# A fourth sample-state buffer, per-step spills of turned results, and a sample tile with features on the partitions, in a hybrid mLSTM and pooling layer

## The edit

In each step sample states rotate over four buffers, and a state is loaded one step earlier than before. The turned results of a step go to one of three buffers of 128 columns and are stored in each step; before, two buffers of 512 columns were stored every fourth step. DRAM's ysp gets a layout in pieces of 128 tokens, so yTs is read in pieces of 1 KB for each partition, where they were 4 KB. For the sample tile, q, o and z are computed with the features on the partitions and the 64 sample tokens as columns; o and z share one PSUM bank. Its gate is then applied by VectorE when the turned result is copied out, no longer by ScalarE before the turn. On ScalarE the tanh of o comes ahead of the second half of the casts in each step, and in step 16 v and the transposed keys ahead of all casts. VectorE evacuates the next head's sample q ahead of the first half of the state update of step 16.

```diff
-        pj(("o", h, 0), "A", ("o", h))
-        pj(("z", h, 0), "A", ("z", h))
+        pj(("oz", h), "A", ("o", h), ("z", h))
...
     def head_tile_E(h):            # TensorE
-            for fc in range(4):
-                for kc in range(8):
-                    ins = e.matmul(out=b[:, 128 * fc:128 * fc + 128], lhsT=w[:, kc, fc * 128:(fc + 1) * 128], rhs=hnT[:, kc, SEQ:SEQ + 128], start=(kc == 0), stop=(kc == 7))
+        def columns_E(what, h, b, c0):
+            w = weights((what, h))
+            for fc in range(4):
+                for kc in range(8):
+                    ins = e.matmul(out=sixteens(b[:, c0 + 64 * fc:c0 + 64 * fc + 64]), lhsT=w[:, kc, fc * 128:(fc + 1) * 128], rhs=normed(kc, 4), start=(kc == 0), stop=(kc == 7))
+            return ins
+            columns_E("q", h, bank(("q", h, 4, 0)), 0).then_inc(pe_pj, 1)
             tokens("k", h, 0)
+            tokens("v", h, 0)
             if h > 0:
                 chunk_update(h - 1, 16, 2)
-            tokens("v", h, 0)
             k_transpose(h, 0)
-            tokens("o", h, 0)
             scores(h, 0)
...
-            tokens("z", h, 0)
+            b = bank(("oz", h))
+            columns_E("o", h, b, 0)
+            columns_E("z", h, b, 256).then_inc(pe_pj, 1)
...
     def head_chunk(h, c):          # ScalarE
             if c < 16:
                 keys(h, c)
+            else:
+                copy_out(("v", h, c), vt[c % 2][:, :], func=AF.Copy)
+                k_out(h, c)
             if c > 1:
                 gate_norm(h, c - 1)
                 cast(h, c, 0)
                 cast(h, c, 1)
-            copy_out(("v", h, c), vt[c % 2][:, :], func=AF.Copy)
-            k_out(h, c)
+            if c < 16:
+                copy_out(("v", h, c), vt[c % 2][:, :], func=AF.Copy)
+                k_out(h, c)
...
-            if c < 16:
-                cast(h, c, 2)
-                cast(h, c, 3)
...
             copy_out(("o", h, c), to[:, :], func=AF.Tanh, scale=0.5)
-            if c == 16:
-                cast(h, c, 2)
-                cast(h, c, 3)
+            cast(h, c, 2)
+            cast(h, c, 3)
...
     # VectorE
+        def y_gate_E(h):
+            e.wait_ge(pool_GE, h + 1)
+            if h > 0:
+                e.wait_ge(yspE_out, 16 * h)
+            e.wait_ge(pe_tp, tp_done(("y", h, 0)))
+            for mc in range(4):
+                ins = e.scalar_tensor_tensor(out=sixteens(yTE[:, mc, :]), in0=quarters(TP[:, 512 + mc * 128:640 + mc * 128]), scalar=hm[:, 4 * h + mc:4 * h + mc + 1],
+                                             in1=sixteens(GET[h % 2][:, 64 * mc:64 * mc + 64]), op0=ALU.mult, op1=ALU.mult)
+            ins.then_inc(tp_read, 1)
         def head_tail(h):
+            chunk_state(h, 16, 0)
             y_norm(h, 16)
             chunk_state(h, 16, 2)
...
-            chunk_state(h, c, 0)
+            if c < 16:
+                chunk_state(h, c, 0)
...
     # SyncE
+    NSC = 4
+        def y_spill(h, c):
+            k = CH(h, c) - 1
+            e.wait_ge(tp_read, tp_done(("y", h, c)))
+            e.dma_start(out=ysp[(c - 1) // 4, h, (c - 1) % 4], in_=yTb[k % 3][:]).then_inc(ysp_out[k % 3], 16)
...
-                e.dma_start(out=yTs[:, 4 * h:4 * h + 4, :], in_=ysp[g, h]).then_inc(yTs_in, 16)
+                e.dma_start(out=yTs[:, h], in_=ysp.ap()[g, h].rearrange("t p m x -> p t m x")).then_inc(yTs_in, 16)
...
-                if c in (5, 9, 13):
-                    y_spill(h, c // 4 - 1)
+                if c > 1:
+                    y_spill(h, c - 1)
...
-                if CH(h, c) + 1 < 16 * NH:
-                    state_in(CH(h, c) + 1)
+                if CH(h, c) + 2 < 16 * NH:
+                    state_in(CH(h, c) + 2)
```

More of the change, by code:

```diff
@@ L163, in build @@
     m_s = dout("m_s", [4, 16])
-    ysp = nc.dram_tensor("ysp", [4, NH, 128, 4, 512], BF16, kind="Internal")
+    ysp = nc.dram_tensor("ysp", [4, NH, 4, 128, 4, 128], BF16, kind="Internal")
     yspE = nc.dram_tensor("yspE", [NH, 128, 4, 64], BF16, kind="Internal")
@@ L271, in build @@
     qT = [keep("qT%d" % i, [128, 4, 512], BF16) for i in range(2)]
-    qTE = keep("qTE", [128, 4, 128], BF16)
     kw = [keep("kw%d" % i, [128, 512], BF16) for i in range(2)]
@@ L281, in build @@
     SWT = keep("SWT", [128, 128], BF16)
-    yTb = [keep("yTb%d" % i, [128, 4, 512], BF16) for i in range(2)]
     kwE = keep("kwE", [128, 512], BF16)
@@ L285, in build @@
     kTE = keep("kTE", [128, 4, 128], BF16)
-    GE = keep("GE", [128, 512])
+    GET = [keep("GET%d" % i, [128, 256]) for i in range(2)]
     SWTE = keep("SWTE", [128, 128], BF16)
@@ L289, in build @@
     vmeta = keep("vmeta", [128, 512], BF16)
+    qTE = keep("qTE", [128, 4, 128], BF16)
+    yTE = keep("yTE", [128, 4, 64], BF16)
+    assert place[0] <= free0 + 33792, place[0] - free0
+    place[0] = free0 + 33792
+    css_low = keep("Css3", [128, 4, 512])
     QM = keep("QM", [128, 4, 4, 128], BF16)
-    yTE = keep("yTE", [128, 4, 64], BF16)
-    assert place[0] <= free0 + 46912, place[0] - free0
+    assert place[0] <= free0 + 46912
     place[0] = free0 + 46912
@@ L296, in build @@
     Cbf = keep("Cbf", [128, 4, 512], BF16)
-    NSC = 3
+    NSC = 4
     offs_css = place[0]
-    Css = [keep("Css%d" % i, [128, 4, 512]) for i in range(NSC)]
+    Css = [keep("Css%d" % i, [128, 4, 512]) for i in range(NSC - 1)] + [css_low]
     Csb = [keep("Csb%d" % i, [128, 4, 512], BF16) for i in range(2)]
@@ L316, in build @@
     ypS = keep("ypS", [128, 8, 512], BF16)
-    yTs = keep("yTs", [128, 16, 512], BF16)
+    yTs = keep("yTs", [128, NH, 4, 4, 128], BF16)
     assert place[0] <= 229376, place[0]
@@ L320, in build @@
     xr += [keep("xr%d" % i, [128, D]) for i in range(2, 4)]
+    place[0] = place_cb
+    yTb = [keep("yTb%d" % i, [128, 4, 128], BF16) for i in range(3)]
+    assert place[0] <= place_cb + 2 * HOLE
     place[0] = place_cb
@@ L546, in build @@
     Cp_out = [sem("Cp_out%d" % i) for i in range(2)]
-    ysp_out = [sem("ysp_out%d" % i) for i in range(2)]
+    ysp_out = [sem("ysp_out%d" % i) for i in range(3)]
     yspE_out, yTs_in, ypS_in, m_out, nTs_out, nTp_out, pools_copy, pools_out, poolp_out = (
@@ L552, in build @@
         sem("pe_" + n) for n in ("tp", "pj", "wcol", "decb", "S", "nd", "num", "snum", "cu"))
-    act_sq, act_tp, act_pj, act_lf, act_dec, act_w, act_thr, act_GR, act_GRE, act_af, act_sqy, act_vm, act_vmeta, act_cb, act_ef = (
-        sem("act_" + n) for n in ("sq", "tp", "pj", "lf", "dec", "w", "thr", "GR", "GRE", "af", "sqy", "vm", "vmeta", "cb", "ef"))
+    act_sq, act_pj, act_lf, act_dec, act_w, act_thr, act_GR, act_af, act_sqy, act_vm, act_vmeta, act_cb, act_ef = (
+        sem("act_" + n) for n in ("sq", "pj", "lf", "dec", "w", "thr", "GR", "af", "sqy", "vm", "vmeta", "cb", "ef"))
     dve_nfb, dve_xn, dve_dec, dve_w, dve_thr, dve_DM, dve_decb, dve_wcol, dve_nbS, dve_mnew, dve_mask, dve_cu, dve_nb, dve_den, dve_var, dve_varE, dve_yln, dve_ylnE = (
         sem("dve_" + n) for n in ("nfb", "xn", "dec", "w", "thr", "DM", "decb", "wcol", "nbS", "mnew", "mask", "cu", "nb", "den", "var", "varE", "yln", "ylnE"))
+    tp_read = sem("tp_read")
     dve_pj, dve_u, dve_y = (sem("dve_" + n) for n in ("pj", "u", "y"))
@@ L582, in tp_bank @@
             if tp_use[key] > 0:
-                e.wait_ge(act_tp, tp_use[key])
+                e.wait_ge(tp_read, tp_use[key])
         def tokens(what, h, t):
@@ L701, in scores @@
         def scores(h, c):
-            e.wait_ge(act_tp, tp_done(("k", h, c)))
+            e.wait_ge(tp_read, tp_done(("k", h, c)))
             if c == 0:
@@ L755, in sample_num, with head_tile_E @@
             ins.then_inc(pe_snum, 1)
-        def head_tile_E(h):
-            b = bank(("q", h, 4, 0))
-            w = weights(("q", h))
+        def columns_E(what, h, b, c0):
+            w = weights((what, h))
             for fc in range(4):
                 for kc in range(8):
-                    ins = e.matmul(out=b[:, 128 * fc:128 * fc + 128], lhsT=w[:, kc, fc * 128:(fc + 1) * 128], rhs=hnT[:, kc, SEQ:SEQ + 128], start=(kc == 0), stop=(kc == 7))
-            ins.then_inc(pe_pj, 1)
+                    ins = e.matmul(out=sixteens(b[:, c0 + 64 * fc:c0 + 64 * fc + 64]), lhsT=w[:, kc, fc * 128:(fc + 1) * 128], rhs=normed(kc, 4), start=(kc == 0), stop=(kc == 7))
+            return ins
+        def head_tile_E(h):
+            columns_E("q", h, bank(("q", h, 4, 0)), 0).then_inc(pe_pj, 1)
             tokens("k", h, 0)
+            tokens("v", h, 0)
             if h > 0:
                 chunk_update(h - 1, 16, 2)
-            tokens("v", h, 0)
             k_transpose(h, 0)
-            tokens("o", h, 0)
             scores(h, 0)
@@ L872, in tile_inputs @@
             w = weights(("a", 0))
-            e.wait_ge(act_tp, tp_done(("x", t)))
+            e.wait_ge(tp_read, tp_done(("x", t)))
             for dc in range(4):
@@ L883, in inputs_of_pool @@
                 x_transpose(t)
-            e.wait_ge(act_tp, tp_done(("x", 0)))
```

(83 more changed lines are left out.)

4 lines of the change are left out of this document (removed).

## What the kernel has to compute

```python
hn = rmsnorm(x, norm_g)
proj = jnp.einsum('btd,dn->btn', hn, w_in)                 # 1024 -> 14344
a_pool, z_pool, q, k, v, o, z_m, i_pre, f_pre, g_pool, g_mlstm = split_projection(proj)
y_pool = multiscale_pool(pool_buf, a_pool, pos0, w_pool, pool_scale) * jax.nn.silu(z_pool)
...
# mlstm, one chunk
s = jnp.einsum('bhtd,bhsd->bhts', q, k) * w_intra
num = jnp.einsum('bhts,bhsv->bhtv', s, v) + w_inter[..., None] * jnp.einsum('bhtd,bhdv->bhtv', q, C)
den = jnp.sum(s, axis=-1) + w_inter * jnp.einsum('bhtd,bhd->bht', q, n)
h = num / jnp.maximum(jnp.abs(den), jnp.exp(-m_t))[..., None]
C_new = decay[..., None, None] * C + jnp.einsum('bhsd,bhsv->bhdv', kw, v)
...
h = ((h - mu) * lax.rsqrt(var + EPS)).reshape(B, T, MLSTM_WIDTH) * mh_norm_g
y_mlstm = jax.nn.sigmoid(o) * h * jax.nn.silu(z_m)
u = (jax.nn.sigmoid(g_pool) * jnp.einsum('btp,pd->btd', y_pool, w_branch_pool)
     + jax.nn.sigmoid(g_mlstm) * jnp.einsum('btm,md->btd', y_mlstm, w_branch_mlstm))
x_out = x + jnp.einsum('btd,de->bte', u, w_out)            # then a final rmsnorm
```

## Where the time went without the edit

| what | before |
|---|---|
| time, three runs | 1402.24, 1486.17, 1582.91 us |
| the profiled execution's own time | 1403.31 us |
| its span, slowest core | 1401.7 us (the others from 1390.6) |
| TensorE busy | 1348.6 us (96%) |
| VectorE, ScalarE, GpSimd busy | 762.6, 665.8, 435.1 us |
| head stages, TensorE idle for VectorE's QM, in all | 1.7 us |
| chain of waits: TensorE, DMA, VectorE | 85%, 5%, 3% |
| DMA | 246.50 MB, 176 GB/s |
| load of one sample state, issue to landing | 10.9 us (median of 64) |
| yTs from ysp, 512 KB, issue to landing | 7.3 us (median of 32) |

### One profiled run, no edit

How to read it: one execution, slowest core, us unless ns; L and a number is a source line. 1 busy time by engine, 2 the same in 40 slices (tenths; PEclk the granted TensorE clock), 3 DMA queues, 4 the chain that set the end, 5 groups by cost and what they waited for, 6 DMA issues and landing times.

```text
span 1401.7 us, 27900 instructions; the slowest of 8 cores (1390.6 to 1401.7 us)
## 1 busy us (share of the span) xinstructions
PE 1348.6 (96%) x8352; PEld 652.7 (47%) x8352; DVE 762.6 (54%) x1495; ACT 665.8 (48%) x1287; POOL 435.1 (31%) x400
## 2 busy tenths in 40 slices
PE   4999999999899999999999999999989999999997
PEld 3644544444444444444444444444434445444453
DVE  1696525675674756774756773756772222224426
ACT  3844435566555666655666655665651111112212
POOL 3550013444442544443544443534440000000001
PEclk8999999999999999999999999999999999999999
DMA  9968183877983997983998984997999326826505
GB/s 188 211 97 149 54 183 88 200 172 175 218 198 126 221 220 198 234 200 136 218 216 203 226 209 135 214 208 201 229 236 219 117 101 137 207 90 215 186 4 195
DMA packets 135276, 246.50 MB, mean 176 GB/s; under 512 B 8460, under 2 KB 48396, under 8 KB 135116
## 3 DMA queue, kind: packets, MB, share of 16 engines
q1 hardware_dynamic: 95040, 205.70, 52.8%
q0 software_dynamic: 40096, 39.02, 19.9%
HBM read 190.32 MB, written 94.11 MB: 203 GB/s over the span
## 4 chain that ended last, share of the span: by engine, by line
PE 85%; DMA 5%; DVE 3%; issue 3%; ACT 2%; POOL 0%; SPq 0%; DVEq 0%; ACTq 0%; POOLq 0%
PE PJ L591 23%; PE PJ L617 9%; PE PJ L600 7%; PE NUM L733 3%; PE CU L666 3%; PE PJ L995 3%; PE CU L995 3%; PE PJ L945 3%; DMA Css<-sC 3%; PE NUM L945 2%; PE CU L945 2%; PE SN L995 2%; PE NUM L677 1%; DVE Css L1483 1%; PE CU L982 1%
## 5 line engine op out<-in xcount | busy, mean ns | idle before, releaser
L591 PE MATMUL PJ<-ring,hnT 128*128 128x512 bf16 x1664 | 381.9, 379 | 1.7 <-DVE QM L1520 1.7
L591 PEld LDWEIGHTS PJ<-ring,hnT 128*128 128x128 bf16 x1664 | 162.0, 98 | 194.3 <-issue 5.4
L1470 DVE SCALAR_TENSOR_TENSOR Cst<-Cst,decb,CU 128x512 f32<-128x512 f32 x256 | 179.5, 743 | 1.5 <-issue 0.4
L1811 POOL TENSOR_SCALAR to<-to 128x512 f32<-128x512 f32 x64 | 95.5, 1492 | 247.8 <-ACT to L1076 247.7
L1151 ACT ACTIVATE Cbf<-Cst,decb 128x512 bf16<-128x512 f32 x256 | 169.5, 711 | 0.8 <-DVE Cst L1468 0.8
L600 PE MATMUL PJ<-ring,hnT 128*128 128x512 bf16 x512 | 142.7, 381 | 5.0 <-ACT vt L1076 5.0
L1794 POOL CAST Csb<-Css 128x2048 bf16<-128x2048 f32 x64 | 120.9, 1889 | 29.9 <-DMA Css<-sC 29.9
L617 PE MATMUL PJ<-hnT,ring 128*128 128x512 bf16 x576 | 128.4, 379 | 0.0
L1493 DVE SCALAR_TENSOR_TENSOR yln<-NUM,st,GR 128x512 bf16<-128x512 f32 x64 | 48.0, 751 | 101.5 <-ACT GR L1202 98.9
L1814 POOL TENSOR_TENSOR zs<-to,zs 128x512 f32<-128x512 f32 x64 | 81.5, 1274 | 63.3 <-ACT zs L1076 63.1
L1076 ACT ACTIVATE zs<-PJ 128x512 f32<-128x512 f32 x64 | 38.2, 597 | 122.2 <-PE PJ L600 122.2
(11 more groups left out here) (315 smaller groups left out, 2205.2 us busy)
## 6 DMA issues: line engine op xcount, KB each, us to landing
Css<-sC SPq DMA_DIRECT2D x64, 1024.0 KB, 10.9
C_s<-Css SPq DMA_DIRECT2D x64, 1024.0 KB, 8.6
ring<-w_in POOLq DMA_DIRECT2D x28, 1024.0 KB, 18.3
yTs<-ysp SPq DMA_DIRECT2D x32, 512.0 KB, 7.3
xt<-xp SPq DMA_DIRECT2D x16, 512.0 KB, 8.3
ysp<-yTb SPq DMA_DIRECT2D x16, 512.0 KB, 5.3
ypS<-ypsp SPq DMA_DIRECT2D x32, 256.0 KB, 4.2
xr<-xp SPq DMA_DIRECT2D x16, 512.0 KB, 6.7
```

Of the source, the lines that this page charges most:

```text
L591: ins = e.matmul(out=b[:, :], lhsT=hnT[:, kc, c0:c1], rhs=w[:, kc, :], start=(kc == 0), stop=(kc == 7))
L1470: e.scalar_tensor_tensor(out=cst[:, dc, :], in0=cst[:, dc, :], scalar=decb[:, 4 * c + h:4 * c + h + 1], in1=CU[dc % 2][:, :], op0=ALU.mult ...
```

## Expected

The prediction took TensorE, busy 96% of the 1401.7 us span, as the bound: 1401.7 - 10 (work) - 11 (waits) + 3 (scores) + 2 (reload) = 1386 us span, about 1387 us time, range 1375 to 1403 us.

## Timing with the edit

About level: a run takes 0.45% more time than it did.

| | before | after |
|---|---|---|
| time, median of 8 runs | 1404.57 us | 1409.29 us |
| ratio after / before, 95% interval | | 1.0045 [1.003, 1.0059] |
| profiled execution: time, span | 1403.31, 1401.7 us | 1409.34, 1407.8 us |
| TensorE busy | 1348.6 us | 1339.1 us |
| spans of the 8 cores | 1390.6 to 1401.7 us | four at 1386.0 to 1389.2, four at 1403.9 to 1407.8 us |

What follows compares the result with a forecast made beforehand.

Steps and rivals of the forecast that it cites:

- Work removed: Four head stages: sample tile's q, o and z as 96 matmuls of 64 columns save about 2.6 us a head, 10 us in all.
- estimate of 0.03 us for a 64-column matmul: Sample tile's q, o and z: 0.03 us each, from pool-stage trains of eight; 96 of them 2.9 us.
- Waits removed: TensorE's waits for Csb (3.7 us), vt (5.0), to (2.0) end, and most of QM's 1.7 us; together about 11 us.
- New wait of the scores: Sample tile's scores follow the key transpose at once while ScalarE still copies: about 0.8 us a head, 3 us added.
- the term for the reloads: yTs reload in 1 KB pieces at the start of the second merge pass: 2 us of wait added.
- The term for the first pass: First yTs reload of the merge: the forecast's sum adds no wait there.
- the way to a slower kernel: 1 KB pieces lengthen all seven reloads by 7 us each: plus 50, less 20, about 1430 us; over 2% slower 0.06.

## Looking back

### Why the prediction was wrong

The forecast was 1387 us, a gain of 1.2%, from three groups of terms: 10 us of TensorE work removed, 11 us of waits removed, and 5 us of new waits. The kernel took 1409.29 us, 0.45% more than before (1.0045 [1.003, 1.0059]).

**The main cause.** The first reload of the turned results (yTs) at the start of the merge became late, and TensorE stood still for 20.6 to 21.9 us on four cores and 5.3 to 6.1 us on the other four, where it had not waited before. Two things make it together: the reload comes in 1 KB pieces in place of 4 KB, and it is issued 0.6 to 1.1 us ahead of three weight loads of GpSimd's queue or 2.1 to 2.5 us behind the first of them, no longer 6.9 us ahead. The late issue comes from the changed order of SyncE's transfers, not from the faster heads. With 4 KB pieces in DRAM and nothing else different, the changed kernel took 1391.35 us; with the weight loads held back until the reload had landed, 1392.34 us; with both, 1381.65 us, 0.9857 [0.983, 0.9884] of the kernel before. With 1 KB pieces alone put into the kernel before, that kernel took 1416.1 us, 1.0078 [1.0047, 1.0109], and it waited 3.0 to 7.6 us, but only at the later reload that runs beside weight loads.

**Work removed: right.** Forecast were 2.6 us a head for the sample tile's q, o and z with features on the partitions (its own figures, 1.95 and 3.7 less 2.9, give 2.75). Measured: q from 1.78 to 0.93 us, o and z from 3.46 to 1.87 us, so 2.4 us a head, 9.8 us in all. The estimate of 0.03 us for a 64-column matmul, taken from a train of eight in another stage, was 0.029.

**Waits removed: right, and too small.** Forecast were 11 us. TensorE's waits for vt (the values, 5.0 us), Csb (the sample state in bf16, 3.7 us) and to (the tanh of o, 2.0 us) are gone; that for QM (the masked sample queries) went from 1.7 to 0.8 us. The tanh ahead of the casts seems to have given more than its row: an ordinary prompt step, one without the next queries in it, took 10.68 us before and 10.52 us after. The 0.16 us lie right ahead of the sample matmuls, where the listed waits for the tanh were too, but are too short for the list. From the second to the fifteenth step the second head went from 154.53 to 152.25 us, and the third and fourth lost 2.0 and 2.4 us. That is about 9 us over four heads where 2.0 were listed. No run had the tanh order alone, so its share is read from the place of the gap. The sample matmuls start a step at these places in TensorE's timeline (start us first), core 3 before and core 1 after:

```profile
551.88 0.38 PE L677 MATMUL NUM<-vm,kwE 32*128 32x512 bf16 x1
...
562.56 0.37 PE L677 MATMUL NUM<-vm,kwE 32*128 32x512 bf16 x1
...
573.24 0.37 PE L677 MATMUL NUM<-vm,kwE 32*128 32x512 bf16 x1
```
```profile
491.91 0.38 PE L682 MATMUL NUM<-vm,kwE 32*128 32x512 bf16 x1
...
502.43 0.38 PE L682 MATMUL NUM<-vm,kwE 32*128 32x512 bf16 x1
```

**New wait of the scores: right, mis-sized.** Forecast 3 us for the scores that now follow the turned keys at once; measured 4.7 us in four waits.

The heads together gained 21.2 us (mean of the cores' starts of the merge, 15.6 to 25.0), where these terms had given 18.

**The step that failed** was the term for the reloads: "I add 2 us there", and only at the start of the second pass of the merge. There the wait grew by 3.0 us (1.2 to 4.2), and with the slow matmuls behind it the price was about 5. The term for the first pass was put at nothing without a reason, and it was 21.8 us on the slowest core. The forecast did not ask when that reload would be issued, or what would run beside it. Before, it was issued 0.4 us behind the first merge matmul on every core, 6.9 us ahead of the weight loads, and had 19.4 us until TensorE needed it. After, it was issued 6.3 to 9.9 us behind that matmul and had 9.5 us left on core 1, while the weight loads (7.3 and 7.4 us behind it) and TensorE's need (19.8 and 19.1 us) kept their places. The forecast named the 1 KB pieces as the way to a slower kernel, but as a price of 7 us on each of seven reloads. There are eight, and TensorE waited for two; these two waits cost 25 us more than before on the slowest core, the slow matmuls behind them left out.

The late issue has its cause in the change. In step 15 of the last head the new spill of each step now stands ahead of the loads of ypS (1 MB, also for the merge) and of the store of sample state 62, and the reload waits for that store, since it overwrites that state's buffer. So the store goes out 6.9 us ahead of the first merge matmul, no longer 10.7, and the loads of ypS start 2 us ahead of it, no longer 5. It took 16.4 us on core 1, where the last stores took 6.9 to 9.1 us on core 3 before. With only the spill and the loads of ypS put back in order, the last stores took 11.3 us at most, and the reload went out 0.9 to 2.2 us behind the first merge matmul and 5 to 7 us ahead of the weights on every core, though the heads were as fast (first merge matmul at 1017.3 us in the mean of the cores, against 1017.4). That kernel took 0.9959 [0.9932, 0.9987] of the kernel before: the waits near 20 us were gone, but one of 10.3 us was left. Why a reload with that start still took up to 24.0 us to land stays open.

The pieces cost time by taking turns with those of the other queue. While the reload ran beside the weights, SyncE's queue and that of the weights moved 2667 and 2901 packets in 31 us; with 4 KB pieces they moved 986 and 1224 in 19 us, and SyncE's queue got 145 GB/s where it had 98. Alone, 1 KB pieces ran at 286 GB/s. The Trainium skill, "DMA: Bandwidth & Descriptors", section "Queues, rings and completion order", states that each DMA engine goes round the queues it has work for and changes only between packets. By that rule a queue's share of bytes grows with the size of what it moves per turn, and the trace agrees: at like numbers of packets SyncE's share of the bytes went from 51% to 69%.

**A price behind the wait.** The granted clock fell to half, the 1.2 GHz level, in the 21.8 us without matmuls, and the next sixteen took 5.82 us in place of 3.62.

### What to carry to other kernels

When a change puts new transfers into a queue, look at what stands behind them at the end of the stage, and count from issue to use. Here one spill ahead of a store, and the store ahead of a reload, took the reload's time to spare from 19.4 to 9.5 us, and together with the 1 KB pieces that cost more than the 21 us won in the heads.

Lay a spilled tensor out for its reload, since the layout that keeps the store simple cut the reload into 1 KB pieces. The same stores with the four pieces of a partition side by side in DRAM brought 4 KB pieces back and 18 us with them. Transfers that nothing needs for 100 us, such as the weights of the next pass, are better held behind the one that is waited for: held back until the reload had landed, they made no wait of TensorE, and the kernel went from 1409.29 to 1392.34 us.

### What the runs showed that was not expected

- Pieces of 1 KB moved 286 GB/s with no other queue active and 98 GB/s beside the weight loads; their size alone said little.
- A difference of 2.8 us in the order of two issues (0.6 us ahead of the weight loads or 2.2 us behind) parted the cores into two classes, 18.8 us apart in span (1389.0 and 1407.8 us).
- The list of waits hid some 7 us (the 9 us of four heads less the 2.0 listed): gaps of 0.16 us in each ordinary step lay below what it lists, and only the distance from step to step showed them.
